# Single PSUM bank for the attention values, three shared transpose banks, and two reads moved between engines

### What does this kernel compute?

```python
def block(c):                                     # one tile of 128 queries
    s = einsum('bqkgd,bnkd->bkgqn', qc, k_cmp) - slopes * dist
    p_cmp = masked_softmax(s, dist >= 0)          # branch CMP: 63 compressed keys
    o_cmp = einsum('bkgqn,bnkd->bqkgd', p_cmp, v_cmp)
    imp = einsum('bkgqn,nj->bkqj', p_cmp, ov)     # importance of 16 key blocks
    score = where(forced, FORCE_SCORE, where(valid, imp, -1.0))
    _, idx = lax.top_k(score, k_sel)              # 8 of 16 blocks
    ...
    o_slc = einsum('bkgqn,bkqnd->bqkgd', p, vs)   # branch SEL: the chosen blocks
    ...
    o_win = einsum('bkgqs,bskd->bqkgd', p, vw)    # branch WIN: the last 256 keys
    return gc[..., 0:1] * o_cmp + gc[..., 1:2] * o_slc + gc[..., 2:3] * o_win
```

### What was edited?

- The values of all groups are summed in bank 6. Before its first value product, a group that follows a CMP group waits until VectorE has read those values; one that follows a WIN or SEL group waits until the values have been copied to SBUF.
- The copy of the WIN and SEL values to SBUF (`copy_values`) moves from VectorE to ScalarE, to the head of the step, that is, behind the exponentials of slot j-1 and ahead of the copies of the transposed weights of slot j-1. The last group's copy moves into the SSD's ScalarE program.
- The transposes share three banks, 4, 5 and 7, in turn; a user waits for the one three turns earlier. The transposed-back values (`turn_values`) now take a turn in these banks as well.
- The importance products are issued in `compressed_values`, ahead of the wait for bank 6, instead of at the end of the step; VectorE reads them in `read_values` instead of at the head of the next step.

```diff
@@ -973,15 +973,14 @@
     score_rows = M["score_rows"].rearrange("p (a c j) -> p a c j", a=2, c=NT)
     neg, coef, *den = (M["att_small"][:, i * 24:(i + 1) * 24].rearrange("p (b h) -> p b h", b=3) for i in range(4))
     o_T = M["misc"][:, 2048:3072].rearrange("p (b n) -> p b n", b=2)
-    o_bank = lambda gi: 6 + gi % 2
+    O_BANK, TURN_BANKS = 6, (4, 5, 7)
 
     gates_exp = sem("gates_exp")
     q_rows = M["q_rows"]
     scores_full, max_ready, exp_done = sem("scores_full"), sem("maxima_ready"), sem("exp_done")
     wT_full, wT_done = sem("weights_transposed"), sem("weightsT_copied")
     pv_done, o_read = sem("slot_values_done"), sem("values_read")
-    oT_copied, o_turned = sem("valuesT_copied"), sem("values_turned")
-    imp_steps = sem("importance_full_then_read")
+    oT_copied, o_turned, imp_read = sem("valuesT_copied"), sem("values_turned"), sem("importance_read")
     sel_ready, sel_full, sel_rows = sem("selection_ready"), sem("selection_transposed"), sem("selection_rows")
     prep_full, prep_steps = sem("ssd_constants_full"), sem("ssd_constants_steps")
     z_full, z_copied = sem("z_full"), sem("z_copied")
@@ -1057,22 +1056,27 @@
     turns_before = lambda gi: sum(1 for x in turned if x < gi)
     turn_at = {last_slot[groups[gi]] + 3: gi for gi in turned}
     imp_at = {last_slot[CMP, c] + 2: c for c in sel_count}
-    bank_users, copy_use, sel_use, imp_use, prep_use = [], [], {}, {}, None
-    for j in range(J + 2):
+    bank_users, copy_use, sel_use, imp_use, turn_use, prep_use = [], [], {}, {}, {}, None
+    for j in range(J + 3):
+        if j in imp_at:
+            imp_use[imp_at[j]] = len(bank_users)
+            bank_users.append((imp_read, sel_count[imp_at[j]]))
+        if j in turn_at:
+            while j == J + 2 and TURN_BANKS[len(bank_users) % 3] != 7:
+                bank_users.append(bank_users[-3])
+            turn_use[turn_at[j]] = len(bank_users)
+            bank_users.append((o_read, turn_at[j] + 1))
         if 1 <= j <= J:
             for k in range(len(banks_of(j - 1))):
                 copy_use.append(len(bank_users))
                 bank_users.append((wT_done, len(copy_use)))
-        if j in imp_at:
-            imp_use[imp_at[j]] = len(bank_users)
-            bank_users.append((imp_steps, 2 * sel_count[imp_at[j]]))
         if j in sel_at:
             sel_use[sel_at[j]] = len(bank_users)
             bank_users.append((sel_rows, sel_count[sel_at[j]]))
         if j == prep_at:
             prep_use = len(bank_users)
             bank_users.append((dt_sem, 7))
-    bank_of = lambda use: 4 + use % 2
+    bank_of = lambda use: TURN_BANKS[use % 3]
 
     queries_at = {0: [(1, 0), (1, 1)], 1: [(1, 2), (1, 3)]}
     for c in range(1, NT - 1):
@@ -1105,8 +1109,8 @@
     def tensor(pe):
         def transpose_bank(use):
 
-            if use >= 2:
-                pe.wait_ge(*bank_users[use - 2])
+            if use >= 3:
+                pe.wait_ge(*bank_users[use - 3])
             return bank_of(use)
 
         def scores(j):
@@ -1150,17 +1154,25 @@
 
         def bank_is_free(gi):
 
-            if gi >= 2:
-                pe.wait_ge(o_read, gi - 1)
+            if groups[gi - 1][0] == CMP:
+                pe.wait_ge(o_read, gi)
+            else:
+                pe.wait_ge(oT_copied, turns_before(gi))
 
         def compressed_values(j):
 
             gi, br, c, pairs = slots[j]
             pe.wait_ge(wT_done, copies_before[j + 1])
             rows = [weightsT(j, 0)[:, r * P:(r + 1) * P] for r in pairs]
-            bank_is_free(gi)
+            if c in sel_count:
+                bank = transpose_bank(imp_use[c])
+                for r in pairs:
+                    nc.tensor.matmul(ps[:, bank, r * NG * N_BLK:(r + 1) * NG * N_BLK], rows[r], v_cmp[:, NG * HD:CMP_V],
+                                     start=True, stop=True)
+            if gi >= 1:
+                bank_is_free(gi)
             for r in pairs:
-                last = nc.tensor.matmul(ps[:, o_bank(gi), r * P:(r + 1) * P], rows[r], v_cmp[:, 0:NG * HD], start=True, stop=True)
+                last = nc.tensor.matmul(ps[:, O_BANK, r * P:(r + 1) * P], rows[r], v_cmp[:, 0:NG * HD], start=True, stop=True)
             last.then_inc(pv_done, 1)
 
         def values(j):
@@ -1173,24 +1185,17 @@
             for b, blk in enumerate(blocks):
                 for g in range(NG):
                     x = (b * NG + g) * m
-                    last = nc.tensor.matmul(ps[g * HD:(g + 1) * HD, o_bank(gi), pairs[0] * P:(pairs[-1] + 1) * P],
+                    last = nc.tensor.matmul(ps[g * HD:(g + 1) * HD, O_BANK, pairs[0] * P:(pairs[-1] + 1) * P],
                                             vals[br][:, blk, g, 0:HD], weightsT(j, x // 4)[:, x % 4 * P:(x % 4 + m) * P],
                                             start=(b == 0), stop=(b == len(blocks) - 1))
             last.then_inc(pv_done, 1)
 
-        def importance(c):
-            j = last_slot[CMP, c]
-            bank = transpose_bank(imp_use[c])
-            for r in slots[j][3]:
-                last = nc.tensor.matmul(ps[:, bank, r * NG * N_BLK:(r + 1) * NG * N_BLK], weightsT(j, 0)[:, r * P:(r + 1) * P],
-                                        v_cmp[:, NG * HD:CMP_V], start=True, stop=True)
-            last.then_inc(imp_steps, 1)
-
         def turn_values(gi):
 
             pe.wait_ge(oT_copied, turns_before(gi) + 1)
+            bank = transpose_bank(turn_use[gi])
             for r in range(GQ):
-                last = nc.tensor.transpose(ps[:, o_bank(gi), r * P:(r + 1) * P], o_T[:, turns_before(gi) % 2, r * P:(r + 1) * P],
+                last = nc.tensor.transpose(ps[:, bank, r * P:(r + 1) * P], o_T[:, turns_before(gi) % 2, r * P:(r + 1) * P],
                                            ident[:, :])
             last.then_inc(o_turned, 1)
 
@@ -1233,8 +1238,6 @@
                 z_pieces(piece_at[j][1], piece_at[j][2])
             for k in range(n_t):
                 transposes(j - 1, k)
-            if j in imp_at:
-                importance(imp_at[j])
             if j in sel_at:
                 selection(sel_at[j])
             if j == prep_at:
@@ -1255,6 +1258,10 @@
                                             accum_out=den[c % 2][:, br, h:h + 1])
             last.then_inc(exp_done, 1)
 
+        def copy_values(gi):
+            act.wait_ge(pv_done, last_slot[groups[gi]] + 1)
+            nc.scalar.activation(o_T[:, turns_before(gi) % 2, :], ps[:, O_BANK, :], ACT.Copy).then_inc(oT_copied, 1)
+
         def copy_weights(j):
             for k, blocks in enumerate(banks_of(j)):
                 use = copies_before[j] + k
@@ -1263,6 +1270,8 @@
                 nc.scalar.activation(weightsT(j, k)[:, 0:w], ps[:, bank_of(copy_use[use]), 0:w], ACT.Copy).then_inc(wT_done, 1)
 
         for j in range(J + 1):
+            if j in turn_at:
+                copy_values(turn_at[j])
             if j >= 1:
                 copy_weights(j - 1)
             if j < J:
@@ -1276,6 +1285,7 @@
                 o.mark(nc.scalar.activation(head_rows[:, 1, :], head_rows[:, 1, :], ACT.Exp))
                 o.done(nc.scalar.activation(flat(0), flat(6), ACT.Exp, scale=-1.0))
                 nc.scalar.activation(flat(0), flat(0), ACT.Ln, bias=1.0).then_inc(dt_sem, 1)
+        return lambda: copy_values(len(groups) - 1)
 
     def vector(dve):
         o = Order(dve, ord_dve)
@@ -1317,7 +1327,8 @@
         def read_values(gi):
 
             br, c = groups[gi]
-            O = ps[:, o_bank(gi), :].rearrange("p (r g d) -> p g r d", r=GQ, g=NG)
+            bank = O_BANK if br == CMP else bank_of(turn_use[gi])
+            O = ps[:, bank, :].rearrange("p (r g d) -> p g r d", r=GQ, g=NG)
             dst, tmp = by_head(o_att[:, c, :]), by_head(M["o_tmp"])
             gate_at = {CMP: 0, SEL: 1, WIN: 2}[br]
             d, f = (v[:, br, :] for v in (den[c % 2], coef))
@@ -1331,6 +1342,12 @@
                 dve.wait_ge(pv_done, last_slot[br, c] + 1)
                 o.done(nc.vector.tensor_tensor(dst, O, fb, ALU.mult))
                 dve.sem_inc(o_read, 1)
+                if c in sel_count:
+                    imp_all = ps[:, bank_of(imp_use[c]), 0:GQ * NG * N_BLK].rearrange("p (r g j) -> p g r j", r=GQ, g=NG)
+                    o.done(nc.vector.tensor_tensor(imp_h.rearrange("p (g r j) -> p g r j", g=NG, r=GQ), imp_all,
+                                                   d.rearrange("p (g r) -> p g r", g=NG).unsqueeze(3)
+                                                   .broadcast_to([P, NG, GQ, N_BLK]), ALU.mult))
+                    dve.sem_inc(imp_read, 1)
             else:
                 dve.wait_ge(o_turned, turns_before(gi) + 1)
                 nc.vector.tensor_tensor(tmp, O, fb, ALU.mult).then_inc(o_read, 1)
@@ -1338,18 +1355,6 @@
                 o.done(nc.vector.tensor_tensor(o_att[:, c, :], o_att[:, c, :], M["o_tmp"], ALU.add))
                 if gi == len(groups) - 1:
                     dve.sem_inc(rows_done, 1)
-
-        def copy_values(gi):
```

(21 more changed lines are left out.)

### What does the profiler show before the change?

The page is one execution under the profiler, slowest core; times in us unless marked ns, Lnnn a source line. Parts: engine busy times, 40 slices in busy tenths (PEclk is TensorE's granted clock), DMA queues, the critical chain, the costliest instruction groups (busy, mean ns, idle before and its releaser), DMA issues.

```text
span 1043.1 us, 14082 instructions
## 1 busy us (share of the span) xinstructions
PE 1004.7 (96%) x4535; PEld 564.7 (54%) x4536; DVE 654.6 (63%) x1646; ACT 340.3 (33%) x958; POOL 176.8 (17%) x214
## 2 busy tenths in 40 slices
PE   8999999999999889999998999999989999999997
PEld 5544475444545455666667875555564444444443
DVE  3331121445455798887743998755679787878885
ACT  3321122111125677776665863232110000000000
POOL 0030051110000310000000400111021333333333
PEclk8999999999999999999999999999999999999999
DMA  7311042012000200000001404222659879999332
GB/s 265 104 40 34 1 84 80 1 40 81 26 1 1 81 1 2 1 2 2 1 1 49 155 12 126 111 111 101 242 164 375 282 256 329 371 378 345 117 111 93
DMA packets 73688, 119.26 MB, mean 114 GB/s; under 512 B 13888, under 2 KB 53152, under 8 KB 73632
## 3 DMA queue, kind: packets, MB, share of 16 engines
q1 hardware_dynamic: 62544, 87.59, 25.0%
q0 software_dynamic: 11088, 30.95, 8.4%
HBM read 105.41 MB, written 21.50 MB: 122 GB/s over the span
## 4 chain that ended last, share of the span: by engine, by line
PE 53%; DVE 10%; ACT 5%; issue 2%; DMA 0%; POOL 0%; DVEq 0%; POOLq 0%; ACTq 0%
PE ps L1856 16%; PE ps L1866 8%; PE ps L2179 5%; PE ps L1137 4%; PE ps L1148 4%; PE ps L1176 4%; PE ps L1213 3%; ACT big_u L1263 2%; PE ps L2189 2%; ACT ring_gate_up L1254 2%; DVE ring_gate_up L1313 1%; PE ps L2210 1%; DVE big_u L2398 1%; DVE misc L293 1%; DVE ring_down L2520 1%
## 5 line engine op out<-in xcount | busy, mean ns | idle before, releaser
L1670 DVE STREAM_TRANSPOSE big_w<-big_w 32x256 f32<-32x256 f32 x384 | 167.3, 436 | 31.5 <-DMA big_w<-hn_dram,misc 25.2
L1856 PE MATMUL ps<-ring_gate_up,big_w 128*128 (+1 forms) x400 | 179.8, 592 | 0.3 <-ACT big_w L1910 0.3
L519 PE MATMUL ps<-big_w,big_u 128*128 128x512 f32 (+1 forms) x448 | 177.3, 551 | 1.4 <-DMA big_w<-in_w_in 1.4
L519 PEld LDWEIGHTS ps<-big_w,big_u 128*128 128x128 f32 x448 | 84.8, 194 | 79.3 <-issue 72.7
L1856 PEld LDWEIGHTS ps<-ring_gate_up,big_w 128*128 128x128 f32 x400 | 73.9, 190 | 83.8 <-issue 83.7
L1254 ACT ACTIVATE ring_gate_up<-ring_gate_up,big_w 128x64 f32<-128x64 f32 (+8 forms) x192 | 105.8, 557 | 1.1 <-DVE big_w L1313 1.1
L1313 DVE CUSTOM_DVE_ANT_0 ring_gate_up<-ps,ring_down 128x384 f32<-128x384 f32 (+7 forms) x128 | 73.8, 629 | 36.0 <-PE ps L1137 35.4
L1263 ACT ACTIVATE big_u<-ps 128x512 f32<-128x512 f32 (+1 forms) x126 | 68.3, 582 | 80.7 <-PE ps L1148 80.5
L1866 PE MATMUL ps<-ring_down,big_w 128*128 x200 | 90.0, 593 | 0.6 <-ACT big_w L1900 0.6
L1148 PE MATMUL ps<-ident,ring_gate_up 128*128 128x128 f32 x488 | 70.3, 281 | 13.5 <-ACT big_u L1263 8.0
L1148 PEld LDWEIGHTS ps<-ident,ring_gate_up 128*128 128x128 f32 x488 | 52.4, 141 | 35.2 <-ACT big_u L1263 15.6
(11 more groups left out here) (394 smaller groups left out, 1420.2 us busy)
## 6 DMA issues: line engine op xcount, KB each, us to landing
ring_gate_up<-in_w_gate SPq DMA_DIRECT2D x16, 1024.0 KB, 8.7
ring_gate_up<-in_w_up SPq DMA_DIRECT2D x16, 1024.0 KB, 12.8
ring_down<-in_w_down SPq DMA_DIRECT2D x16, 1024.0 KB, 14.6
misc<-in_x SPq DMA_DIRECT2D x16, 512.0 KB, 3.7
big_w<-in_w_in SPq DMA_DIRECT2D x6, 1024.0 KB, 7.1
big_w<-in_w_out SPq DMA_DIRECT2D x8, 512.0 KB, 5.0
hn_dram<-big_u SPq DMA_DIRECT2D x8, 512.0 KB, 2.7
out<-ring_gate_up SPq DMA_DIRECT2D x8, 512.0 KB, 4.1
```

What stands on the lines that cost most here:

```text
L519: last = nc.tensor.matmul(ps[:, b, 0:width], uT[:, k, c * P:(c + 1) * P], wbuf[:, n % 2, k, 0:width], start=(k == 0), stop=(k == KD - 1))
L1670: last = nc.vector.transpose(dst[j * 32:(j + 1) * 32, :, i * 32:(i + 1) * 32], src[i * 32:(i + 1) * 32, :, j * 32:(j + 1) * 32])
L1856: last = nc.tensor.matmul(ps[:, 2 + b, :], xT[:, b, k, :], ring_gu[:, bass.ds(at + k * 2 * D_EXP, BANK)], start=(k == 0), stop=(k == KD - 1))
```

### How fast was the old version?

| | |
|---|---|
| time, median of 3 runs | 1040.25 us (1040.09 to 1044.81) |
| profiled execution | 1044.81 us, span 1043.1 us |
| busy share of TensorE (PE), VectorE (DVE), ScalarE (ACT), GpSimd (POOL) | 96%, 63%, 33%, 17% |
| 380 to 420 us: PE, DVE, ACT busy | 36.76, 35.01, 31.18 us of 40 |
| 460 to 500 us: PE, DVE, ACT busy | 37.70, 30.60, 29.35 us of 40 |
| 500 to 530 us: PE, DVE, ACT busy | 28.23, 19.17, 20.26 us of 30 |

### What happened to the run time?

Run time went up by 3.9%.

| | before | after |
|---|---|---|
| time, median | 1040.17 us (4 runs) | 1082.59 us (4 runs, 1080.61 to 1083.20) |
| ratio, 95% interval | | 1.0394 (1.0363 to 1.0425) |
| span of the profiled execution | 1043.1 us | 1079.9 us |
| from the attention's start to the SSD's first L1518 (before) or L1519 (after) | about 260 us | about 298 us |
| from there to the output projection (L2189, L2191) | 62.1 us | 62.8 us |

The kernel is 3.9% slower, four times the loss that was forecast, and the whole loss lies in the attention: behind it the two kernels run alike.

What follows compares the result with a forecast made beforehand. TensorE was taken to set the pace in the attention; 17 us of new border waits less 7 us gained made the kernel 10 us slower, 1050 us, with a range of 1039 to 1060 us.

Steps and rivals of the forecast that it cites:

- the borders: Attention, between groups: eight WIN to SEL cost 10 us, six SEL to CMP 8 us, 17 us in all.
- the new wait at the borders between groups: With one values bank, the next group's first products wait for ScalarE's copy behind the exponentials, about 0.6 us of copy.
- 1.3 us for each from WIN to SEL: At a WIN to SEL border the values start at 518.0 instead of 516.76, 1.3 us later; eight cost 10 us.
- 1.0 or 2.1 us for each from SEL to CMP: At SEL to CMP borders products start 2.1 us later; six cost 2 x 2.1 + 4 x 1.0 = 8 us.
- hide behind other products: A few early borders were taken to hide behind other products, so that the borders cost 17 us in all.
- relief of 1.1 us at four borders: At four of six SEL to CMP borders the importance products, 1.08 us, fill half of the gap.
- a smaller gain of the third bank: Where turned values or importance join the rotation, about 10 of the 30 steps, little is gained.
- the gain of the third bank: Three transpose banks remove TensorE's wait for ScalarE's copy: 20 times 0.25 to 0.49, or 5 to 10 us.
- VectorE's freed time: VectorE loses 0.69 us for each values copy, but TensorE hardly ever waits for it, so little gain.
- 17 - 7 = 10 us: Whole kernel: border cost of 17 us less a gain of 7 us, 10 us slower; chance of slower 0.67.

### Why the forecast had the direction right and the size wrong

**The cause of the loss.** Two PSUM reads sit in the wrong place of an engine's program, and TensorE now waits for both. ScalarE copies the values out of their only bank behind the exponentials of the step (26.2 us of TensorE waits), and VectorE reads the importance products behind two larger reads, while a bank that the transposes need is held (12.7 us). Behind eight of the eleven longer waits TensorE then worked for a while at half clock; the same matmuls kept it busy for 14.2 us more than with both reads moved. With the copy moved ahead of the exponentials the kernel took 1050.95 us, with the importance read moved forward 1063.07 us, with both 1032.69 us, against 1082.59 us as changed and 1040 to 1042 us before. The forecast's sum failed in three terms: the borders were put too low, and the importance read and the clock at nothing.

**Right: the new wait at the borders between groups.** The forecast said that with one bank the next group's value products wait for a copy that stands behind the exponentials. They do, 15 times, 26.2 us in all. That it is the place in ScalarE's program and not its load is shown by the run that moved the copy alone: the same 16 copies, 0.9 us of waits. That the single bank matters is shown by the run with the late copy on ScalarE and two banks for the values: no value product waited for the copy there, and the kernel lost 8.4 us against the kernel before. In these traces ScalarE and VectorE do their work strictly in the order of their programs, however small the read is that others wait for: the importance read of 0.29 us started at 425.26 us, behind reads of 0.69 us at 422.32 and 424.43. The Trainium skill says so too, in "PSUM — Partial Sum Buffer", section "Engine vs sequencer instructions".

**Mis-sized: the price of one border.** The forecast took 17 us for the borders: 1.3 us for each from WIN to SEL, 1.0 or 2.1 us for each from SEL to CMP. Measured were 26.2 us: 16.1 us in eight waits ahead of SEL groups, 2.0 us each, and 10.1 us in seven waits ahead of CMP groups, 1.4 us each. (The eight are seven borders from WIN to SEL and the last one, from SEL to SEL; the seven are six from SEL to CMP and the first one, from WIN to CMP, which the forecast did not count.) The price of the first kind had been read from one border late in the attention, where the step ahead of the copy has two exponentials. The four late borders cost what was forecast, 1.29 to 1.38 us each. The four early ones, with four to eight exponentials and at one also three small preparations of the SSD, cost 2.13 to 3.14 us. The borders to CMP groups had about the forecast price, 2.15 us each for the early ones and 0.55 to 1.05 us for those with importance products; but the early ones did not hide behind other products, as the forecast assumed.

**Missed: the importance read.** The forecast noted that the importance products move ahead of the wait for the bank, and counted this as relief of 1.1 us at four borders; that their bank joins the shared rotation it counted only as a smaller gain of the third bank. It did not ask when their bank comes free. VectorE reads them only behind the turned values of one group and the compressed values of the next; the second bank of transposes in the same step needs that bank, so that TensorE waits 3 us, four times. This term, 12.7 us of waits and 19.5 us of time by the run that moved the read, was absent from the sum.

**Missed: the clock.** The forecast added up waits at full clock. After eight of the eleven waits of over 2 us the granted clock was at its lower level, 1.2 GHz, for some us of work: 12 products that take 1.52 us at full clock took 2.83 us. Over the attention the clock was 0.95. With both reads moved it was 1.00, and the same matmuls in the same order kept TensorE busy for 236.31 us instead of 250.51 us: the clock cost about 14.2 us, not much less than the whole loss that was forecast for the borders.

**About right: the gain of the third bank.** The wait of the third bank of transposes for ScalarE's copy, 8.0 us in 32 waits over the attention, is gone, and where no other wait is in the way, 12 transposes take 1.53 us in one piece instead of 2.0 us in two, so that TensorE's busy time falls too. Two rows of the kernel before, then one after the change:

```profile
476.69 1.09 PE L1148 MATMUL ps<-ident,ring_gate_up 128*128 128x128 f32 x8
478.04 0.66 PE L1148 MATMUL ps<-ident,ring_gate_up 128*128 128x128 f32 x4 [0.25 <-ACT big_u L1263]
```
```profile
396.25 1.53 PE L1152 MATMUL ps<-ident,ring_gate_up 128*128 128x128 f32 x12
```

Forecast were 5 to 10 us. The run with both reads moved is 9.7 us faster than the kernel before (1042.37 - 1032.69), about that size. This gain includes what VectorE's freed time may bring; the two were not separated, and no run has two banks for the values together with an early copy on ScalarE.

So the sum over the attention reads: with both reads in good places the change gains 9.0 us there by the profiles (260.2 to 251.2 us); the late reads then add 32.8 us of idle time (the two waits, 25.3 us that the early copy removes and 12.7 us, less some 5 us by which TensorE's other idle time is shorter) and 14.2 us of slower work. That makes the 38.0 us by which the attention grew. The forecast was 17 - 7 = 10 us.

### What carries over to other kernels?

When two buffers become one, or a buffer joins a shared rotation, the reader that frees it is on the critical path of whoever writes next: look at what stands ahead of that read in its engine's program, and put it as early as its data allow. Check every user of the rotation, the small ones too: a read of 0.29 us held TensorE for 3 us because two other reads stood ahead of it. Price a new wait from several places and not from one, and allow for what the clock may take afterwards.

### What was not expected of the hardware?

Waits of much the same length had different consequences for the clock. In the changed kernel, of the 19 waits for the two late reads eight were of 0.55 to 1.38 us; the granted clock behind each of them was 1.00. Of the eleven of 2.13 to 3.64 us, eight were followed by stretches of 4.5 to 7.1 us with a mean granted clock of 0.52 to 0.76, and three by full clock, the longest among them (L1175 are value products that waited for ScalarE's copy, L1152 transposes that waited for the importance read):

```profile
361.16 1.65 PE L1175 MATMUL ps<-big_w,big_u 128*128 128x128 f32 x8 [2.16 <-ACT misc L1263]
...
462.29 1.09 PE L1152 MATMUL ps<-ident,ring_gate_up 128*128 128x128 f32 x8 [3.64 <-DVEq L1350]
```
```profile
361.10:365.60 4.50, 4.44 (x24) 4.33 (x24) 3.20 (x8) 0.91 (x2) 4.50 (x3) 0.62 0.02 4
```
```profile
462.20:468.00 5.80, 5.55 (x45) 3.81 (x45) 2.95 (x8) 4.28 (x12) 0.00 (x0) 1.00 0.00 0
```

After 2.16 us of waiting eight value products took 1.65 us, where 1.16 us is usual, and the stretch ran at 0.62; after 3.64 us eight transposes took their usual 1.09 us and the stretch ran at 1.00. So a wait of 2 to 4 us costs its own length and sometimes more. By the length of the eight stretches and their granted clock (4.50 us x (1 - 0.62) for the one shown), an estimate, the clock cost about 1.7 us behind seven of the waits and 3.0 us behind the eighth.

The other runs show that the length does not decide. With only the copy moved forward, all four waits for the importance read, 3.01 to 3.64 us, were followed by stretches of 4.8 to 6.0 us at a mean of 0.51 to 0.65; of the same four waits in the changed kernel two were. And with only the importance read moved forward, a wait of 1.05 us was enough: the eight value products behind it took 1.53 us instead of 1.16, and the granted clock was 0.58 over 4.06 us. What decides stays open here.
